# Keys of twelve token tiles projected by columns in groups of four, with their reciprocal norms broadcast through DRAM

**Profiler page.** The page is one execution under the profiler, slowest core; times in us unless marked ns, Lnnn a source line. Parts: engine busy times, 40 slices in busy tenths (PEclk is TensorE's granted clock), DMA queues, the critical chain, the costliest instruction groups (busy, mean ns, idle before and its releaser), DMA issues.

```text
span 421.3 us, 5415 instructions; the slowest of 8 cores (417.4 to 421.3 us)
## 1 busy us (share of the span) xinstructions
PE 400.8 (95%) x2052; PEld 338.3 (80%) x2052; DVE 274.0 (65%) x457; ACT 203.2 (48%) x307; POOL 62.2 (15%) x109
## 2 busy tenths in 40 slices
PE   1999999999999999999999999999999899899994
PEld 1999987888888888888878888888888678688783
DVE  1887978999977766425351264453378998987252
ACT  3857846617534533432930142333354985865120
POOL 0030102502000000205110031111110131321000
PEclk9999999999999999999999999999999999999999
DMA  6999935456547714812220452222102410492211
GB/s 183 310 290 321 325 121 177 172 181 192 179 144 224 222 61 155 299 50 96 100 100 2 111 189 100 98 70 72 61 2 56 173 71 7 173 273 71 81 50 50
DMA packets 17513, 59.06 MB, mean 140 GB/s; under 512 B 1872, under 2 KB 2512, under 8 KB 17232
## 3 DMA queue, kind: packets, MB, share of 16 engines
q1 hardware_dynamic: 16768, 57.42, 41.9%
q10 hardware_dynamic: 720, 1.30, 1.2%
HBM read 54.52 MB, written 4.19 MB: 139 GB/s over the span
## 4 chain that ended last, share of the span: by engine, by line
PE 78%; DVE 7%; issue 5%; DMA 5%; ACT 4%; SPq 0%; DVEq 0%; POOLq 0%; POOL 0%; ACTq 0%
PE banks L1526 65%; PE banks L1555 4%; PE banks L1599 3%; PE banks L1711 3%; DVE scores L1163 3%; PE banks L1731 2%; DMA conv_back<-conv_spill 2%; DMA own_all<-own_first 2%; DVE probs L1193 1%; DMA x_raw<-x_cols 1%; ACT x_hi L653 1%; DVE late_lo L1016 1%; ACT conv_out L684 1%; ACT probs_t L840 0%; ACT keys L703 0%
## 5 line engine op out<-in xcount | busy, mean ns | idle before, releaser
L1526 PE MATMUL banks<-kv_hi,x_hi 128*128 128x512 f32 x256 | 100.9, 394 | 0.0
L1526 PE MATMUL banks<-kv_lo,x_hi 128*128 128x512 f32 x256 | 99.8, 390 | 0.0
L1526 PE MATMUL banks<-kv_hi,x_lo 128*128 128x512 f32 x256 | 99.8, 390 | 0.0
L1526 PEld LDWEIGHTS banks<-kv_lo,x_hi 128*128 128x128 f32 x256 | 48.1, 188 | 10.3
L1526 PEld LDWEIGHTS banks<-kv_hi,x_hi 128*128 128x128 f32 x256 | 48.1, 188 | 9.9 <-DVE x_lo L1016 0.3
L1526 PEld LDWEIGHTS banks<-kv_hi,x_lo 128*128 128x128 f32 x256 | 48.1, 188 | 9.6
L1016 DVE TENSOR_TENSOR w_lo<-w_raw,w_hi 128x1024 fp32r<-128x1024 f32 x36 | 43.4, 1221 | 16.4 <-ACT w_hi L638 16.3
L1096 DVE SCALAR_TENSOR_TENSOR conv_out<-conv_in,small,conv_out 128x256 f32<-128x256 f32 x120 | 48.9, 479 | 0.0
L638 ACT CAST w_hi<-w_raw 128x1024 fp32r<-128x1024 f32 x35 | 36.1, 1046 | 24.1 <-DMA w_raw<-w_early 24.0
L703 ACT CAST keys<-banks 64x512 fp32r<-64x512 f32 x32 | 18.6, 582 | 59.4 <-PE banks L1599 59.0
L1108 DVE TENSOR_SCALAR values<-banks,value_scale 128x512 f32<-128x512 f32 x16 | 12.0, 751 | 40.8 <-PE banks L1526 40.6
(11 more groups left out here) (172 smaller groups left out, 682.8 us busy)
## 6 DMA issues: line engine op xcount, KB each, us to landing
w_raw<-w_early SPq DMA_DIRECT2D x35, 512.0 KB, 5.2
x_raw<-x_cols SPq DMA_DIRECT2D x16, 512.0 KB, 4.0
late_raw<-w_late SPq DMA_DIRECT2D x12, 512.0 KB, 4.7
rows_late<-x_rows SPq DMA_DIRECT2D x11, 512.0 KB, 5.1
kv_raw<-w_early SPq DMA_DIRECT2D x8, 512.0 KB, 15.9
rows_early<-x_rows SPq DMA_DIRECT2D x5, 512.0 KB, 5.1
b_raw<-w_early SPq DMA_DIRECT2D x4, 512.0 KB, 16.8
gate_spill<-gate_piece SPq DMA_DIRECT2D x4, 512.0 KB, 5.7
```

Source lines behind the costliest of these rows:

```text
L1526: done = nc.tensor.matmul(out, a, w, start=first and part == 0, stop=last and part == 2)
```

**Timings so far.**

| quantity | value |
|---|---|
| time, median of 3 runs (lowest to highest) | 422.33 us (421.77 to 422.77) |
| the profiled execution's own time / its span on the slowest core | 423.35 us / 421.3 us |
| spans of the 8 cores | 417.4 to 421.3 us |
| TensorE matmuls busy | 400.8 us (95%), 2052 instructions |
| TensorE weight loads busy (they overlap matmuls) | 338.3 us (80%) |
| VectorE / ScalarE / GpSimd busy | 274.0 us (65%) / 203.2 us (48%) / 62.2 us (15%) |
| share of the chain that ended last: TensorE / VectorE / DMA / ScalarE | 78% / 7% / 5% / 4% |
| one convolution tap step on VectorE (four make a tap) | 479 ns |
| granted TensorE clock, mean of a core | 0.998 to 1.000 |

**Task.**

```python
h = rmsnorm(x, norm_pre_g[l])
proj = h @ w_in[l]
u_c, z_c, q, k, v, z_a, g = split_cols(proj)
...
y_c = conv_branch(u_c, z_c, conv_w[l], conv_b[l], conv_ln_g[l], conv_ln_b[l], w_conv_proj[l])
...
k = k.reshape(B, S, N_HEADS, 2, HEAD_DIM)
v = v.reshape(B, S, N_HEADS, V_DIM)
o = diff_attention(q, k, v, lam, lambda_init, subln_g[l])
```

**Patch.** Tiles 0 to 3 keep the old path. For tiles 4 to 15, in three groups of four, the roles are exchanged: a 128-column block of the key weights (one head) is stationary and 512 tokens, four x tiles, are moving, so that the result `kt` already has channels on partitions and is not transposed. A token's reciprocal norm then lies along the free axis: one transpose per group turns four columns of `rstd` into rows, ScalarE copies them out, a store writes them to DRAM, and a load broadcasts the 512 values to all partitions; VectorE multiplies each `kt` by them. The x tiles get six buffers in place of two, so that four stay while the group's keys and values are made. The order changes with it: `g1`, `g2` and `g3` follow `g0` with no token tile between them; the keys of tiles 14 and 15 are made in the third group, ahead of the seam; and at the seam the query transposes stand directly before the first scores. Buffers move to make room: the distance table, the query parts, the attention parts and the first two late weight chunks among them, and the late chunks are split one place later.

```diff
--- before.py
+++ after.py
@@ -48,7 +48,29 @@
...
+GROUP = 4
...
+SLOT = {0: 4, 1: 5, 2: 4, 3: 5, 4: 0, 5: 1, 6: 2, 7: 3, 10: 4, 11: 5, 8: 0, 9: 1, 14: 2, 15: 3, 12: 0, 13: 1}
...
+    def by_columns(g, heads=range(N_HEADS)):
+        return [("kt", g, h) for h in heads]
+
+    def values_of(g):
+        return [("v", t) for t in range(GROUP * g, min(GROUP * (g + 1), SEAM))]
+
     jobs = [("zc", c) for c in range(CT)] + tokens(0) + own("q")
-    jobs += tokens(1) + own("za") + own("g0")
-    jobs += tokens(2) + own("g1") + own("g2")
-    jobs += tokens(3) + own("g3")
-    jobs += tokens(4) + tokens(5) + own("conv_t")
-    jobs += tokens(6) + own("conv_back")
-    jobs += tokens(7) + [("yc", i, half) for i in range(OWN) for half in range(2)]
-    for t in range(8, SEAM):
-        jobs += tokens(t)
+    jobs += tokens(1) + own("za") + own("g0") + own("g1") + own("g2") + own("g3")
+    jobs += tokens(2) + [("r_t", 1)] + tokens(3) + own("conv_t") + by_columns(1, (0, 1)) + own("conv_back") + by_columns(1, (2, 3))
+    jobs += [("yc", i, half) for i in range(OWN) for half in range(2)] + values_of(1)
+    jobs += [("r_t", 2)] + by_columns(2) + values_of(2) + [("r_t", 3)] + by_columns(3) + values_of(3)
     return jobs
...
 def last_jobs():
-    jobs = [("k", SEAM), ("q_t", 0), ("q_t", 1), ("k", SEAM + 1)]
+    jobs = [("q_t", 0), ("q_t", 1)]
     for s in range(2):
-        jobs += scores_of(s) + [("k_t", SEAM + s), ("q_t", s + 2), ("v", SEAM + s)]
+        jobs += scores_of(s) + [("q_t", s + 2), ("v", SEAM + s)]
     for s in range(2, STEPS):
         mine = scores_of(s)
...
+            elif t in (4, 5, 6):
+
+                wait_filled(sp, ("g3", OWN - 1))
+            elif t == 7:
+
+                wait_used(sp, stream_at(GATE3, 1))
             elif t >= 2:
 
-                wait_filled(sp, ("v", t - 2))
-            sp.dma_start(x_raw[t % 2][:, :, :].rearrange("p k c -> p (k c)"), dram["x_cols"][t, :, :])\
-                .then_inc(x_loaded[t % 2], 16)
+                wait_filled(sp, ("v", before_in_slot(t)))
+            sp.dma_start(x_raw[SLOT[t]][:, :, :].rearrange("p k c -> p (k c)"), dram["x_cols"][t, :, :])\
...
+        def turn_rstd(g):
+
+            wait_drained(sp, ("r_t", g))
+            sp.dma_start(dram["rstd_rows"][GROUP * g:GROUP * (g + 1), :], rstd_turned[0:GROUP, :])\
+                .then_inc(rstd_stored, 16)
+            sp.wait_ge(rstd_stored, 16 * g)
+            if g >= 2:
+
+                wait_drained(sp, ("kt", g - 1, N_HEADS - 1))
+            sp.dma_start(rstd_all[:, :], dram["rstd_rows"][GROUP * g:GROUP * (g + 1), :].rearrange("t p -> (t p)")
+                         .unsqueeze(0).to_broadcast((P, GROUP * P))).then_inc(rstd_loaded, 16)
 
         def spill_gates(n):
             for i in range(OWN):
...
         load_rows(3)
         load_stream(GATE0, (1, 2, 3))
         load_stream(GATE1)
+        load_rows(4)
         spill_gates(0)
-        load_stream(GATE2, (0,))
-        load_x(4)
-        load_rows(4)
-        load_stream(GATE2, (1, 2, 3))
-        load_stream(GATE3, (0,))
+        load_stream(GATE2)
+        load_rows(5)
         spill_gates(1)
-        load_stream(GATE3, (1, 2, 3))
+        load_stream(GATE3)
+        load_rows(6)
         load_stream(CONV_OUT, (0,))
         spill_gates(2)
-        load_x(5)
-        load_stream(CONV_OUT, (1, 2, 3))
-        load_rows(5)
-        load_rows(6)
+        load_stream(CONV_OUT, (1,))
+        load_rows(7)
+        load_x(7)
+        for t in (4, 5, 6):
+            load_x(t)
+        load_stream(CONV_OUT, (2, 3))
         spill_gates(3)
+        load_x(10)
+        sp.wait_ge(ssq_ready, EARLY_ROWS)
         for n in range(2):
             sp.wait_ge(gate_spilled[n], 16)
+            if n == 0:
+                sp.wait_ge(gate_spilled[3], 16)
             sp.dma_start(gate_c[:, :, n * BANK:(n + 1) * BANK], dram["gate_spill"][n]).then_inc(gate_c_loaded, 16)
-        for t in range(6, TILES):
-            load_x(t)
-            if t + 1 < TILES:
-                load_rows(t + 1)
-            if t == 10:
-
-                for i in range(OWN):
-                    for half in range(2):
-                        wait_drained(sp, ("yc", i, half))
-                sp.dma_start(dram["conv_spill"], gate_c[:, :, :]).then_inc(conv_spilled, 16)
+        turn_rstd(1)
+        load_x(11)
+        load_rows(8)
+        load_rows(9)
+        for i in range(OWN):
+            for half in range(2):
+                wait_drained(sp, ("yc", i, half))
+        sp.dma_start(dram["conv_spill"], gate_c[:, :, :]).then_inc(conv_spilled, 16)
+        load_x(8)
+        load_rows(10)
+        load_x(9)
+        load_rows(11)
+        load_x(14)
+        load_rows(12)
+        load_x(15)
+        turn_rstd(2)
+        for t in (13, 14, 15):
+            load_rows(t)
+        load_x(12)
+        load_x(13)
+        turn_rstd(3)
...
+        def split_columns(g, h):
+
+            n = column_turn(g, h)
+            wait_drained(act, ("kt", g, h))
+            for m in range(MAPS):
+                rows = slice(m * HEAD_DIM, (m + 1) * HEAD_DIM)
+                nc.scalar.copy(keys[rows, h, m, group_columns(g)], k_rows[rows, n % 2, :]).then_inc(kt_hi_ready, 1)
+
+        def turn_norms(g):
+
+            wait_filled(act, ("r_t", g))
+            if g >= 2:
+                act.wait_ge(rstd_stored, 16 * (g - 1))
...
+        def scale_columns(g, h):
+
+            job, n = ("kt", g, h), column_turn(g, h)
+            wait_filled(dve, job)
+            dve.wait_ge(rstd_loaded, 16 * g)
+            if n == 0:
+
+                wait_filled(dve, ("k_t", ROW_TILES - 1))
+            if n >= 2:
+
+                dve.wait_ge(kt_lo_ready, n - 1)
+            nc.vector.tensor_tensor(k_rows[:, n % 2, :], bank(job), rstd_all[:, :], ALU.mult).then_inc(drains(job), 1)
+
+        def split_columns(g, h):
+
+            n = column_turn(g, h)
+            dve.wait_ge(kt_hi_ready, MAPS * (n + 1))
+            for m in range(MAPS):
+                high = slice(m * HEAD_DIM, (m + 1) * HEAD_DIM)
+                low = slice((1 - m) * HEAD_DIM, (2 - m) * HEAD_DIM)
+                done = nc.vector.tensor_tensor(keys[low, h, m, group_columns(g)], k_rows[high, n % 2, :],
+                                               keys[high, h, m, group_columns(g)].bitcast(F32), ALU.subtract)
+            done.then_inc(kt_lo_ready, 1)
...
+        def key_columns(g, h):
+
+            for t in range(GROUP * g, GROUP * (g + 1)):
+                wait_x(pe, x_lo_ready, t)
+            out = claim(("kt", g, h))
+            cols = slice(h * P, (h + 1) * P)
+            slots = x_parts[:, :, :, :, :].rearrange("p (a b) y k n -> p a b y k n", b=2)
+            picked = slice(0, 3, 2) if g == 2 else slice(0, 2)
+            for k in range(KD):
+                high, low = slots[:, picked, :, 0, k, :], slots[:, picked, :, 1, k, :]
+                for part, (w, x) in enumerate(((kv_hi[0], high), (kv_hi[0], low), (kv_lo[0], high))):
+                    done = nc.tensor.matmul(out.rearrange("p (a b n) -> p a b n", a=2, b=2), w[:, k, cols], x,
+                                            start=k == 0 and part == 0, stop=k == KD - 1 and part == 2)
+            fills(done, ("kt", g, h))
+
+        def turn_norms(g):
+
+            pe.wait_ge(rstd_ready, GROUP * (g + 1))
+            out = claim(("r_t", g))
+            done = nc.tensor.transpose(out[0:GROUP, 0:P], rstd[:, GROUP * g:GROUP * (g + 1)], ident[:, :])
+            fills(done, ("r_t", g))
...
         pe.wait_ge(conv_step, TAPS * CT)
         for i in range(OWN):
             turn(("conv_t", i), [conv_out[:, c, i * P:(i + 1) * P] for c in range(CT)])
-        tokens(6)
+        key_columns(1, 0)
+        key_columns(1, 1)
         for i in range(OWN):
             wait_drained(pe, ("conv_t", i))
             turn(("conv_back", i), [ln_rows[:, i, c * P:(c + 1) * P] for c in range(CT)])
-        tokens(7)
+        key_columns(1, 2)
+        key_columns(1, 3)
         conv_out_rows()
-        for t in range(8, SEAM):
-            tokens(t)
+        for t in range(GROUP, 2 * GROUP):
+            token_rows("v", t)
+        for g in range(2, KEY_GROUPS):
+            turn_norms(g)
+            for h in range(N_HEADS):
+                key_columns(g, h)
+            for t in range(GROUP * g, min(GROUP * (g + 1), SEAM)):
+                token_rows("v", t)
 
         def turn_query(s):
 
@@ -1704,7 +1897,8 @@
             if b == 0 and m == 0:
                 wait_drained(pe, ("q_t", s))
 
-                wait_drained(pe, ("k_t", 4 * key_blocks(s) - 1))
+                wait_drained(pe, ("k_t", ROW_TILES - 1))
+                pe.wait_ge(kt_lo_ready, column_turn(key_blocks(s) - 1, N_HEADS - 1) + 1)
...
-        token_rows("k", SEAM)
         turn_query(0)
         turn_query(1)
-        token_rows("k", SEAM + 1)
         for s in range(2):
             for piece in pieces(s):
                 score(s, *piece)
-            turn_keys(SEAM + s)
```

(214 more changed lines are left out.)

63 lines of the change are left out of this document (26 added, 37 removed).

**Estimate beforehand.** It took TensorE's matmul slots, almost gapless from the second token tile to the seam, as the bound. Terms -5.4 + 0.4 + 2.2 + 0.8 - 0.5 = -2.5 us gave 419.8 us, range 416.8 to 423.0 us, 0.75 faster.

**After the run.** The edit saved 0.51% of the run time.

The changed kernel took 419.85 us (median of 13 runs, 419.03 to 422.19) against 422.33 us (421.37 to 423.33, 13 runs): the ratio is 0.9949, with a 95% interval of 0.9934 to 0.9963, so 1.6 to 2.8 us faster, 2.2 us in the middle, where the medians differ by 2.5 us. The profiled execution took 419.51 us; its spans are 413.0 to 417.7 us, and the page is of core 5, the longest.

What follows compares the result with a forecast made beforehand.

Steps and rivals of the forecast that it cites:

- the smaller terms: Beside transposes and seam: norm turns about +0.4 us, gate-group stalls +0.8 us, lost key splits after the seam -0.5 us.
- Twelve tiles' transposes are worth 5.4 us: TensorE, second token tile to seam: removing four transposes from each of twelve tiles, 0.45 us a tile, saves 5.4 us.
- The key blocks by columns cost what the key rows did: TensorE's key matmuls: the 512-column count stays, 24 for each head and group in place of 24 for each tile.
- The norms through DRAM stay off the path: Key groups: three norm turns give back about 0.4 us; VectorE's new-key work hides behind at least five microseconds of matmuls.
- The seam costs 2.2 us: At the seam: nothing covers the query's transposes and split, so first scores start about 2.2 us after the last matmul.
- The five gate groups in a row cost 0.8 us: Five gate groups: a 512 KB chunk wanted each 2.7 us, landing in 5.3 us, gives 0.8 us of stalls.
- After the seam VectorE's chain gains 0.5 us, from the missing key splits: After the seam: VectorE's chain sets the pace and loses the last two tiles' key splits, some 0.5 us gained.
- The strongest way to the other side: Chunk ring, g1 to g3: twelve chunks each half a microsecond late, 6 us of stalls, about 425 us; slower had chance 0.16.

**Why the prediction was right: the transposes were worth what they cost, and the seam took two fifths of it back.**

The forecast was 419.8 us, faster by 2.5 us; the time is 419.85 us, faster by 2.5 us by the medians and by 2.2 us by the ratio (1.6 to 2.8). The main cause of the gain is the removal of the key transposes from TensorE's unbroken run: with 48 transposes put back into the changed kernel and nothing else altered it took 426.0 us, 5.4 us more by the ratios to the kernel before. What keeps the gain at half of that is the new wait at the seam: with the last values moved in there as a cover the kernel took 417.52 us. The two main terms, the transposes and the seam, are right in mechanism and size; that the forecast falls within 0.1 us of the median is luck: the smaller terms came out better than forecast by over 1 us together, and the slowest core, by which the time goes, does not show it. Step by step:

1. **Twelve tiles' transposes are worth 5.4 us.** Right. It was read from the distance of token tiles in the chain (22.76 us for two tiles, 21.86 us of it matmuls) and not from the 272 ns that one transpose lasts, by which 48 would have been 13 us: the transposes overlap in the pipeline. Put back, they cost 5.4 us by the ratios and 5.8 us in the trace, in one stretch and equally on all cores. One thing was placed wrongly: those of tiles 14 and 15 stood not ahead of the seam but behind the first scores, where they were worth about as much (item 6).
2. **The key blocks by columns cost what the key rows did.** Right: 24 matmuls in 5.45 us on either side, with four x tiles as the moving operand. The forecast took this for granted and the trace bears it out; a slower read of four separate pieces would have shown here.
3. **The norms through DRAM stay off the path.** Right: TensorE's three turns appear in the chain with 0.11 us each, the broadcasts landed 3.1 to 5.1 us after their issue, and their longest effect was a VectorE idle for 5.0 to 5.8 us, once on each core, while TensorE ran on through the following key blocks.
4. **The seam costs 2.2 us.** Right in size and cause. TensorE waits 0.9 us for VectorE to empty the bank of the last values and 1.0 us for the split of the query, and the transposes and hops fill the rest. The forecast counted 2.2 us from the last matmul to the first scores, with the transposes in it; that distance was 2.5 us, and 2.2 us is what the cover saves up to the first scores on every core, the transposes not among it. What the forecast did not have is that this pause can also lower TensorE's clock, which cost another 1.6 us or so on two of the eight cores of the profiled execution.
5. **The five gate groups in a row cost 0.8 us.** As a cost right in size (0.7 us), half right in cause, but it was weighed against nothing. In these groups TensorE's wait for weight chunks is 0.3 us in the mean of the cores and 0.7 us at most, although the median chunk took 6.7 us to land in place of 5.3. Another 0.4 us in the mean is a wait that the forecast had not named: ScalarE scaled tile 2's key rows only after splitting three x tiles that were still on their way. With that order turned round the wait vanished from all cores, though a gain in time was not shown (419.88 us). The forecast left out what stands against these two: waits of the kernel before up to its seam, 0.4 us for the convolution's low part on all cores and 0.7 to 0.9 us for key rows on two, are gone. All of TensorE's waits between its first matmul and the seam come to 0.9 us a core after and 1.0 us before, so that up to the seam the change costs no waiting on balance.
6. **After the seam VectorE's chain gains 0.5 us, from the missing key splits.** The size was half of what was measured and the cause was wrong. From the first probability transposes to the end 1.0 us is gained, and it is the split of one late weight chunk, which no longer stands in VectorE's unbroken chain in step 3: the whole row of late splits is one place later, and three of them in place of two lie behind the last probability transposes, where no more time is spent than before (40.4 us in the mean either way). With VectorE's late splits put back in their old places the kernel took 421.1 us, 1.0 us more by the ratios, and the stretch between the first and the last probability transposes had its old length again (59.2 to 59.3 us, against 58.2 to 58.3). Where the missing key splits could have shown, from the first scores to the first probability transposes, it is TensorE that sets the pace; the 0.8 us gained there on cores with the full clock is about the price of the eight key transposes that stood there.
7. **The strongest way to the other side, chunks late by half a microsecond each and 425 us, did not come true.** In the gate groups all waits for chunks together were 0.7 us on the worst core, and 1.3 us on another core in the query's group ahead of them.

The terms as measured, -5.8 for the transposes, +0.3 for the turns of the norms, +2.2 for the seam, +0.4 for the clock (1.6 us on two cores of eight), +0.9 - 1.0 for the other waits up to the seam and -1.0 after it, add up to -4.0 us, near the 3.7 us by which the mean core of the two profiled executions differs. The medians differ by 2.5 us. Part of this is the choice of executions: that of before was 1.0 us above its median and that of after 0.3 us below. The rest is that the time is the slowest core's. Over the runs with the spans of all cores on record the mean core's span fell by 3.2 us (419.0 us in 17 runs of before, 415.8 us in 13 of after), and the slowest core's by 2.2 us (420.6 to 418.4): the cores lie further apart after. Why they do is not settled. The clock at the seam is a candidate for the longest runs: with the seam covered, where it did not fall, the four runs lie within 0.9 us, and in each of the three runs of the changed kernel above 420.6 us (421.0, 421.5 and 422.2 us) the slowest core has a mean granted clock of 0.994 or 0.995, as the cores whose clock fell have 0.995 in its trace, while in the other ten it has 0.997 to 1.000. This is a sign and not a proof, as the last microseconds of a core can lower its mean too.

**What to carry to other kernels.**

Where an engine runs without gaps, price an operation by the distance of starts with and without it, not by its duration: a transpose of 272 ns cost 0.11 to 0.12 us here. When work that filled a seam is moved away, look at what it was covering, and leave one independent job between a transpose and the first matmul that needs its split result; that alone was worth as much as the change itself (2.3 us by the medians). On an engine that runs its list in order, put a step that another engine waits for ahead of steps that wait for transfers: here it took away TensorE's wait of 0.4 us in the mean, too little to show in the time.

**What the runs showed of the hardware that was not expected.**

TensorE's clock fell to half at the seam on some cores. Up to there every core had the full clock; then TensorE waited 0.9 and 1.0 us with four transposes between. Core 2 of the changed kernel, then its core 1, which had the same waits (stretch, length, busy us of PE, PEld, DVE, ACT, POOL, granted clock, DMA share, GB/s):

```profile
296.00:298.00 2.00, 0.67 (x5) 0.49 (x5) 0.90 (x3) 0.65 (x2) 1.08 (x4) 1.00 0.73 258
298.00:300.00 2.00, 2.00 (x6) 1.61 (x7) 0.61 (x2) 0.00 (x0) 0.00 (x0) 0.66 0.01 4
300.00:302.00 2.00, 2.00 (x7) 1.53 (x6) 1.52 (x3) 0.35 (x1) 0.30 (x1) 0.50 0.00 0
302.00:304.00 2.00, 2.00 (x10) 1.63 (x10) 0.90 (x4) 1.98 (x3) 0.30 (x1) 0.99 0.00 0
```

```profile
296.00:298.00 2.00, 0.63 (x4) 0.42 (x4) 0.90 (x3) 0.65 (x2) 0.94 (x4) 1.00 0.61 215
298.00:300.00 2.00, 1.84 (x8) 1.56 (x9) 0.93 (x2) 0.00 (x0) 0.14 (x1) 1.00 0.12 47
300.00:302.00 2.00, 2.00 (x11) 1.64 (x10) 1.89 (x6) 1.43 (x2) 0.60 (x2) 1.00 0.00 0
```

On core 2 the granted clock is 0.50 of 2.4 GHz, the lower level of 1.2 GHz, from some moment after 298 us to about 302 us, and the two stretches of 2 us hold six and seven matmuls, where core 1, which kept the full clock, has eight (its scores start 0.2 us later) and eleven. TensorE was already busy with the scores again when the clock fell, up to 1 us after their start. From the first scores to the first probability transposes a core whose clock fell took 18.5 or 18.6 us, the others 16.9 or 17.0 us. The fall showed on two of eight cores after, three with the transposes put back, four with tile 2's keys scaled first, three with the late splits put back, and on none with the seam covered or in the kernel before. Why some cores kept the full clock through the same pause is not shown. The Trainium skill, on the page "TensorE: Matmul & The Clock Gate", section "What's actually happening", says that the clock has two states, 1.2 and 2.4 GHz, and that a gate sets them by how busy TensorE has been of late; the trace agrees, with granted clocks of 0.50 and 1.00, and adds that a pause of some 2.5 us with four transposes inside it was at times enough here.
